# Routing and gather taken from the centred input; norm factor and shift applied behind them; all squares summed with tokens on partitions

### Which function is being tuned?

```python
# first block, feed-forward (four times)
x = x + 0.5 * (silu(rms_norm(x, g) @ w_gate) * (rms_norm(x, g) @ w_up)) @ w_out
# second block, per layer
x = layer_norm(ALPHA * x + mixer(x), ln_g[i, 0], ln_b[i, 0])
f = hier_moe(x, ...)
x = layer_norm(ALPHA * x + f, ln_g[i, 1], ln_b[i, 1])

def hier_moe(x):                       # 4 groups of 4 experts, d_ff 512
    pg = softmax(x @ w_grp + b_grp);  g = argmax(pg)
    le = (x @ w_exp + b_exp)[group g]; top 2 of softmax(le), renormalised
    gate = p(g) * p(expert | g)
    return sum_e gate_e * (silu(x @ w_gate_e) * (x @ w_up_e)) @ w_down_e
```

### What does the change do?

Each of the layer norms ahead of a mixture (0 and 2) now stops at the centred input `xn`. The logits are taken from `xn` times the gain, the product of shift and router weights is put into the bias, and the factor `rstd` is applied to the logits and to the gathered token rows (a scale per partition); the shift is added to the gathered tokens. The residual gets its `rstd` and shift during the first group of experts. Placement copies (`place_t`) and gates are computed between the second and third step of the first group. The mean's first tiles are pre-added by VectorE. In all layer norms and in the feed-forwards the squares are summed with tokens on partitions (a column of 128x1 per token half); root and reciprocal are taken on 128x2, and where a row is needed, `rstd` is put on a diagonal and spread by a matmul of ones.

The diff, cut to its core:

```diff
 class Ffn:
+    def pe_second(self, pe):
+        ...
+        for part in range(2):
+            for kk in range(KD):
+                last = self.pe_half(pe, 1, part, kk)
+                if part == 0 and kk == 6:
+                    self.pe_rows(pe)
+    def pe_rows(self, pe):
+        k, out = self.k, self.ring_bank(2)
+        pe.wait_ge(k.norm_diag, 2 * self.ffn + 2)
+        for t in range(TT):
+            last = pe.matmul(out[:, t * P:(t + 1) * P], k.ones, k.std[:, t * P:(t + 1) * P], ...)
     def pe_sums(self, pe):
-            last = pe.matmul(out, k.ones, k.sq[:, kk], start=kk == 0, stop=kk == KD - 1)
+            for t in range(TT):
+                last = pe.matmul(out[:, t:t + 1], k.sq[:, kk, t * P:(t + 1) * P], k.ones[:, 0:1], ...)
     def dve_root(self, dve):
-        dve.reciprocal(k.rstd[:], k.std[:])
+        dve.reciprocal(k.norm_cols[:, TT:2 * TT], k.norm_cols[:, 0:TT])
+        for t in range(TT):
+            dve.tensor_scalar(k.std[:, t * P:(t + 1) * P], k.ident, k.norm_cols[:, TT + t:TT + t + 1], None, ALU.mult)

 class LayerNorm:
     def pe(self, pe):
+        if self.adds:
+            pe.wait_ge(k.ln_added, self.adds)
+            ...                                   # mean: k.sq[:, 0:2], then k.x[:, 6:8]
+        if self.routes is None:
+            ...                                   # pe_sums by column
+            self.pe_rows(pe)
+            if self.memory:
+                self.memory.pe_turned(pe)
+                self.memory.pe_products(pe)
+            else:
+                k.keep_busy(pe, k.psum[:, 0, :], 12)
+            return
+        for kk in range(KD):
+            last = pe.matmul(out, self.shift(kk).to_broadcast([P, P]), k.w_route[:, self.routes, kk], ...)
+        self.pe_sums(pe, 0)
+        self.pe_sums(pe, 1)
+        self.pe_logits(pe, 0)
+        self.pe_sums(pe, 2)
+        b.filled(self.pe_sums(pe, 3), f"ln_v{i}")
+        for c in (1, 2, 3):
+            last = self.pe_logits(pe, c)
     def act(self, act):
-        if self.memory:
-            act.wait_ge(k.x_ready, 4 * self.before)
-            self.memory.act_turned(act)
         for c in range(3):
             ...                                   # gain and shift of x
+        if self.memory:
+            act.wait_ge(k.x_ready, 4 * self.before)
+            self.memory.act_turned(act)
     def dve(self, dve):
-            self.moe.dve_first(dve, (0, 1))
+            self.moe.dve_first(dve, (1,))         # piece 0 runs in the mixer's end
-            self.moe.dve_first(dve, (2, 3))       # now behind the placement
-        dve.reciprocal(k.rstd[:], k.std[:])
+        self.dve_rstd(dve)                        # 128x2, then the diagonal

 class Moe:
     def pe(self, pe):
-        ...                                       # logits, keep_busy, x0 x2 x1
+        self.pe_x_turned(pe, 0)
+        self.pe_x_turned(pe, 2)
+        self.norm.pe_rows(pe)
+        self.pe_x_turned(pe, 1)
+        self.pe_x_turned(pe, 3)
         ...                                       # ranks, gather
-        ...                                       # place_t, keep_busy 6, gates, keep_busy 4, load_plan
     def pe_slot(self, pe, i, pair, half):
+            if s == 2 and i == 0:
+                self.pe_places(pe)                # gates and place_t
+                pe.wait_ge(sem["places_read"], 4 * self.layer + 4)
     def act_tokens(self, act, gather, c):
-        act.activation(self.x_hi[:, 4 * c:4 * c + 4], ..., ACT.Copy)
+        for n in range(4):
+            ins = act.activation(self.x_hi[:, 4 * c + n], ..., ACT.Identity, bias=self.norm.shift(4 * c + n))
     def dve(self, dve):
         self.dve_route(dve)
+        self.dve_tokens(dve, 0, 0)
+        self.dve_first(dve, (3,))
+        self.dve_tokens(dve, 0, 1)
+        self.dve_gates(dve)
     def dve_slot(self, dve, i, pair, half):
+            if i == 0 and s == 1:
+                self.dve_spread(dve)
+            if i == 0 and 3 <= s < 7:
+                self.norm.dve_scale(dve, s - 3)
```

More of the change, by code:

```diff
@@ L276, in __init__ @@
             "gathered", "xs_hi", "xs_lo", "y_hi", "y_lo", "scattered", "added",
-            "grouped", "shifted", "exped", "placed", "spread", "gates", "planned"))
+            "grouped", "shifted", "exped", "placed", "spread", "gates", "planned", "places", "places_read"))
         self.att_exp, self.att_scaled, self.att_turned, self.att_out = (s("att_" + n) for n in ("exp", "scaled", "turned", "out"))
@@ L284, in __init__ @@
             s("ln_" + n) for n in ("sq", "centred", "rstd", "scaled", "last"))
-        self.layer_norms = 0
+        self.layer_norms = self.ln_adds = 0
+        self.ln_added, self.ln_diag, self.ln_gained_dve, self.ln_gained_act = (
+            s("ln_" + n) for n in ("added", "diag", "gained_dve", "gained_act"))
         self.rope = f32("rope", [P, 2, 2, T])
@@ L682, in pe_gate_up @@
         last.then_inc(k.gu_ready, 1)
+    def pe_second(self, pe):
+        k = self.k
+        pe.wait_ge(k.gu_lo, self.j0 + 2)
+        pe.wait_ge(k.h_ready, self.j0 + 2)
+        for part in range(2):
[3 more added lines that the diff above has]
+                    self.pe_rows(pe)
+        last.then_inc(k.gu_ready, 1)
+    def pe_rows(self, pe):
+        k, out = self.k, self.ring_bank(2)
+        pe.wait_ge(k.norm_diag, 2 * self.ffn + 2)
+        for t in range(TT):
+            last = pe.matmul(out[:, t * P:(t + 1) * P], k.ones, k.std[:, t * P:(t + 1) * P], start=True, stop=True, skip_group_check=True)
+        last.then_inc(k.norm_row, 1)
     def pe_clear(self, pe, bank):
@@ L730, in pe_sums @@
     def pe_sums(self, pe):
-        k, out = self.k, self.ring_bank(2)[:, 0:T]
+        k, out = self.k, self.ring_bank(2)[:, T:T + TT]
         for kk in range(KD):
@@ L734, in pe_sums @@
                 pe.wait_ge(k.norm_sq, 4 * self.norm + kk // 2 + 1)
-            last = pe.matmul(out, k.ones, k.sq[:, kk], start=kk == 0, stop=kk == KD - 1)
+            for t in range(TT):
+                last = pe.matmul(out[:, t:t + 1], k.sq[:, kk, t * P:(t + 1) * P], k.ones[:, 0:1], start=kk == 0 and t == 0,
+                                 stop=kk == KD - 1, skip_group_check=True)
         last.then_inc(k.norm_sum, 1)
@@ L765, in pe @@
             self.pe_very_first(pe)
-        turns, rest = divmod(self.steps - 1, 2)
+        self.pe_second(pe)
+        turns = (self.steps - 2) // 2
         with pe.Fori(0, turns) as i:
             for t in range(2):
[L769 to L774, removed]
+                self.pe_down(pe, t, i * 2 + (self.j0 + t))
+                self.pe_gate_up(pe, t, i * 2 + (self.j0 + t + 2))
+        self.pe_down(pe, (self.steps - 2) % 2, self.j0 + self.steps - 2)
+        pe.wait_ge(k.norm_row_read, self.ffn + 1)
         self.pe_last_down(pe, (self.steps - 1) % 2, self.j0 + self.steps - 1)
@@ L2033, with __init__ @@
 class LayerNorm:
-    def __init__(self, k, row, memory=None):
+    def __init__(self, k, row, memory=None, routes=None):
         self.k, self.row, self.i, self.memory = k, row, k.layer_norms, memory
@@ L2058, in pe @@
         out = b.claim(pe, f"ln_m{i}")[:, 0:T]
-        for kk in range(KD):
[L2060 to L2068, removed]
@@ L2069, in pe @@
-        b.filled(last, f"ln_v{i}")
-        if not self.memory:
-            k.keep_busy(pe, k.psum[:, 0, :], 17)
-        if self.memory:
-            self.memory.pe_turned(pe)
-            self.memory.pe_products(pe)
+        if self.adds:
+            pe.wait_ge(k.ln_added, self.adds)
+            for kk in range(2):
+                pe.matmul(out, k.ones, k.sq[:, kk], start=kk == 0, stop=False)
+            pe.wait_ge(k.x_ready, 4 * self.before)
+            for kk in (KD - 2, KD - 1):
+                last = pe.matmul(out, k.ones, k.x[:, kk], start=False, stop=kk == KD - 1)
+        else:
+            for kk in range(KD):
+                if kk % 2 == 0:
+                    pe.wait_ge(k.x_ready, 4 * (self.before - 1) + (kk // 2 + 1 if self.moe or kk else 2))
+                last = pe.matmul(out, k.ones, k.x[:, kk], start=kk == 0, stop=kk == KD - 1)
@@ new lines, in pe @@
+        b.filled(last, f"ln_m{i}")
+        if self.routes is None:
+            self.sums_to = b.claim(pe, f"ln_v{i}")
+            for c in range(4):
+                last = self.pe_sums(pe, c)
+            b.filled(last, f"ln_v{i}")
+            self.pe_rows(pe)
+            if self.memory:
+                self.memory.pe_turned(pe)
+                self.memory.pe_products(pe)
+            else:
+                k.keep_busy(pe, k.psum[:, 0, :], 12)
+            return
+        pe.wait_ge(k.small_ready, k.small_all)
@@ new lines, in pe @@
+        out = b.claim(pe, f"ln_c{i}")[:, 0:G_N + E_N]
+        for kk in range(KD):
+            last = pe.matmul(out, self.shift(kk).to_broadcast([P, P]), k.w_route[:, self.routes, kk], start=kk == 0, stop=kk == KD - 1)
+        b.filled(last, f"ln_c{i}")
+        self.sums_to = b.claim(pe, f"ln_v{i}")
+        self.logits_to = b.claim(pe, f"ln_lg{i}")
```

(156 more changed lines are left out.)

100 lines of the change are left out of this document (68 added, 32 removed).

### What does the profiler show before the change?

The page is one execution under the profiler, slowest core; times in us unless marked ns, Lnnn a source line. Parts: engine busy times, 40 slices in busy tenths (PEclk is TensorE's granted clock), DMA queues, the critical chain, the costliest instruction groups (busy, mean ns, idle before and its releaser), DMA issues. The chain is left out here.

```text
span 2113.2 us, 34585 instructions
## 1 busy us (share of the span) xinstructions
PE 2044.1 (97%) x14050; PEld 1853.5 (88%) x14050; DVE 1464.0 (69%) x2157; ACT 1114.7 (53%) x1580; POOL 26.3 (1%) x35
## 2 busy tenths in 40 slices
PE   7999999999999999989999989999999889999998
PEld 7999997999999998879999967888888758888886
DVE  5666785666666665576665477788987466888896
ACT  4333733544343445574333456677775455776774
POOL 1000000000000020000000000000000000000000
PEclk9999999999999999999999999999999999999999
DMA  9555322655545543435553532589985514789992
GB/s 310 186 186 184 123 89 92 211 185 186 186 148 185 185 146 100 154 124 189 186 184 124 156 123 100 204 323 368 351 328 207 220 40 160 271 328 337 343 359 93
DMA packets 246671, 421.44 MB, mean 199 GB/s; under 512 B 7716, under 2 KB 135104, under 8 KB 246432
## 3 DMA queue, kind: packets, MB, share of 16 engines
q1 hardware_dynamic: 245632, 418.09, 56.2%
q0 software_dynamic: 544, 1.62, 0.2%
q10 hardware_dynamic: 384, 0.21, 0.1%
HBM read 416.70 MB, written 1.05 MB: 198 GB/s over the span
## 5 line engine op out<-in xcount | busy, mean ns | idle before, releaser
L662 PE MATMUL banks<-x_hi,w_hi 128*128 128x256 f32 x1360 | 385.8, 284 | 0.0
L663 PE MATMUL banks<-x_lo,w_hi 128*128 128x256 f32 x1360 | 384.9, 283 | 0.0
L664 PE MATMUL banks<-x_hi,w_lo 128*128 128x256 f32 x1360 | 384.8, 283 | 0.0
L3318 DVE TENSOR_TENSOR w_lo<-weight_ring,w_hi 128x1024 fp32r<-128x1024 f32 x256 | 300.3, 1220 | 25.4 <-ACT w_hi L3136 16.9
L608 ACT ACTIVATE w_hi<-weight_ring 128x1024 fp32r<-128x1024 f32 x87 | 92.0, 1057 | 419.3 <-PE banks L664 419.2
L624 DVE TENSOR_TENSOR w_lo<-weight_ring,w_hi 128x1024 fp32r<-128x1024 f32 x88 | 107.7, 1224 | 242.4 <-ACT w_hi L608 242.4
L3136 ACT ACTIVATE w_hi<-weight_ring 128x1024 fp32r<-128x1024 f32 x256 | 256.0, 1053 | 36.0 <-PE banks L2966 20.4
L1084 DVE TENSOR_TENSOR pieces<-weight_ring,pieces 128x512 fp32r<-128x512 f32 (+2 forms) x245 | 167.8, 692 | 144.4 <-ACT pieces L1073 141.9
L662 PEld LDWEIGHTS banks<-x_hi,w_hi 128*128 128x128 f32 x1360 | 261.1, 192 | 0.2
L663 PEld LDWEIGHTS banks<-x_lo,w_hi 128*128 128x128 f32 x1360 | 261.1, 192 | 0.1
L664 PEld LDWEIGHTS banks<-x_hi,w_lo 128*128 128x128 f32 x1360 | 261.1, 192 | 0.0
(11 more groups left out here) (406 smaller groups left out, 4079.8 us busy)
## 6 DMA issues: line engine op xcount, KB each, us to landing
weight_ring<-in_ffn_w_in SPq DMA_DIRECT2D x88, 1024.0 KB, 7.6
weight_ring<-in_moe_w_gate SPq DMA_DIRECT2D x64, 1024.0 KB, 6.6
weight_ring<-in_moe_w_up SPq DMA_DIRECT2D x64, 1024.0 KB, 9.0
weight_ring<-in_moe_w_down SPq DMA_DIRECT2D x48, 1024.0 KB, 11.9
weight_ring<-in_ffn_w_out SPq DMA_DIRECT2D x44, 1024.0 KB, 9.8
weight_ring<-in_moe_w_down SPq DMA_DIRECT2D x8, 2048.0 KB, 11.5
weight_ring<-in_hg_w_in SPq DMA_DIRECT2D x12, 1024.0 KB, 8.2
weight_ring<-in_fox_w_in SPq DMA_DIRECT2D x12, 1024.0 KB, 8.4
```

The lines of the kernel that those rows point to most:

```text
L662: pe.matmul(out, w_hi, m_hi, start=start, stop=False, skip_group_check=True)
L663: pe.matmul(out, w_hi, m_lo, start=False, stop=False, skip_group_check=True)
L664: return pe.matmul(out, w_lo, m_hi, start=False, stop=stop, skip_group_check=True)
L3318: dve.tensor_tensor(self.gate_up_piece(s, p, self.w_lo), self.gate_up_piece(s, p), self.gate_up_piece(s, p, self.w_hi.bitcast(F32)), ALU.s ...
```

### How fast was the old version?

| what | before |
|---|---|
| median of the runs | 2118.66 us |
| the profiled execution, its time | 2114.99 us |
| its span in the trace | 2113.2 us |
| TensorE matmul busy | 2044.1 us, 97% |
| VectorE busy | 1464.0 us, 69% |
| ScalarE busy | 1114.7 us, 53% |
| first mixture: first mean matmul to first expert matmul | 1311.33 to 1341.71 us |
| second mixture: the same | 1771.15 to 1800.09 us |

### What was expected?

The prediction took TensorE, 97% busy, to bound the kernel. It summed -9 + 3 + 2.4 + 1 as some 3 to 4 us less, giving 2115 us, range 2106 to 2123; faster 0.45, same 0.35, slower 0.20.

### Faster or slower?

Change in run time: +1.3%.

The changed kernel took 2145.5 us (median of four runs, 2143.3 to 2147.1) against 2118.7 us before: ratio 1.0126, 95% interval 1.0112 to 1.0141. It is 27 us slower where 2115 us was forecast.

A forecast was written before the change was run, and what follows sets the result against it.

The forecast's parts named there:

- Removed filler may let the clock fall for a moment, about 1 us: Heads of the two mixtures, where TensorE only fills in: with filler removed, a brief clock fall costing about 1 us.
- The step that put sums by column as even: Four feed-forwards: 32 passes of about 0.12 us replace 16 in 3.69 us, even; spreading the row adds 0.5 us; about 3 us.
- The third step of the experts: First group of each mixture: less work ahead, so it starts about 5 us and 4 us earlier, 9 us in all.
- The norm with the memory rows: ScalarE does the 3.06 us affine pass ahead of the copies the memory products wait for; products slip by about 2.4 us.
- The last norm: Final layer norm: even, since the shorter reciprocal pays for the diagonal and matmul.
- The rival, VectorE falling behind in the first group's steps: First group's steps: VectorE, with gates, spread and residual scaling added, makes TensorE wait on each; about 2124 us; slower 0.20.
- The prediction's own terms, -9 + 3 + 2.4 + 1: Whole kernel: earlier third steps -9, feed-forwards 3, memory norm 2.4, clock fall 1; stated as some 3 to 4 us less.

### Why was the prediction wrong?

The main cause: summing the squares with one moving column per pass let TensorE's clock fall from 2.4 to 1.2 GHz. With these passes widened from 1 to 128 columns (wide sums), and passes, order and waits left as they were, the kernel took 2119.2 us in place of 2145.5 us: 26 of the 27 us lost. The mean granted clock was 0.977 with the narrow passes and 0.992 with the wide ones. Why a narrow pass brings the clock down was not shown.

**"Removed filler may let the clock fall for a moment, about 1 us" is the step that failed.** It looked for the danger in missing filler, and priced it at 1 us. In the feed-forwards the clock fell where nothing was idle and no filler was taken away: with matmuls and weight loads busy without a gap, the clock stood at 0.50 behind the sums. In the head of the first mixture, where filler was taken away, widening the sums alone, with no filler put back, raised the mean clock from 0.68 to 1.00. Over the whole kernel the time at the lower clock went from about 17 to about 99 us. The Trainium skill ("TensorE: Matmul & The Clock Gate", Part 1) says that the gate follows how busy the engine has been of late, and lists the lower level as that of an idle engine. By the traces, 32 passes of one column, back to back, were followed by the lower level and 32 passes of 128 columns in the same time were not; so an engine that the profile calls busy can still be gated down, and here the measurement goes further than the page.

**The step that put sums by column as even, and the cost of four feed-forwards at about 3 us.** As a count of passes this was about right: with 128 columns the passes took 3.74 us in place of 3.6 to 3.7 us for the row sums. In one trace the kernel with wide sums then stood 0.4 us behind the one before when the first block was done; in a trace of another kernel with the same code up to there it was 8.4 us, with falls of the clock in code that nobody changed, so the 3 us are neither confirmed nor refuted. What the count left out was the speed of what comes next. With the feed-forward part undone alone the kernel took 2134.2 us, 11.3 us less; with it put alone into the kernel before, that one took 13 us more. The step was too low by a factor of about four.

**The third step of the experts was to start 5 us earlier in the first mixture and 4 us in the second, 9 us in all, since less stands ahead of the experts.** The mechanism was right, and so was the size, at full clock. With wide sums the first expert matmul came 19.2 us behind the first mean matmul in place of 30.4 us, and the third step 5.5 and 4.2 us earlier than before. As changed, the head of the first mixture ran at a mean clock of 0.68 and took 27.0 us, and the third step came 2.0 and 3.1 us later than before. The slow clock took back the whole gain.

**What lies behind the third step was taken as unchanged, and it was not.** At full clock it is 2.3 and 2.8 us longer. Adding the shift to the gathered tokens turned one operation of 128x512 into four of 128x128 on ScalarE and again on VectorE, for every half of every group. At the change of group VectorE reaches the next weight split later and TensorE waits up to 1 us at a time. In the kernel with wide sums and with zero matmuls put back between the narrow passes of the mixtures (filler), the single operation put back from the second group on (the shift left out) took it from 2116.9 to 2111.8 us, these stretches from 284.0 and 283.7 us to 281.8 and 281.7 us, and TensorE's waits for VectorE in them from 5.9 to 1.4 us in all. A second cost there, 2.4 and 2.7 us with wide sums, came from the clock again: the gates, 20 passes of 4 columns, now stand right ahead of a full step. With zero matmuls between them it was gone. In the kernel as changed this fall came in the second mixture only.

**The norm with the memory rows: 2.4 us were forecast, since ScalarE's affine pass now stands ahead of the copies that the memory products wait for.** The products began 15.4 us behind the norm's first mean matmul before the change, 16.9 us with wide sums, 17.9 us with filler added in the mixtures, and 19.1 us as changed. The stage with the attention behind it took 1.4, 2.4 and 3.8 us more than the 136.7 us of before. So the size came out as forecast in one kernel, but not by ScalarE's order alone: the copies began 1.5 us later in both kernels with wide sums, and in both the 16 transposes ahead of them fell on a slow clock (3.6 us in place of 2.0 us). No run took ScalarE's order apart by itself. The last norm was even, as forecast (20.7 against 21.0 us).

**The rival, VectorE falling behind in the first group's steps,** was named with 2124 us. Its waits exist, but small: ahead of the third step TensorE waited once for the low half of a weight, 1.0 us in each mixture. In the whole kernel such waits made 5.9 us, against 0.6 us before, most of it at the later groups. It is not what made the kernel slow.

So the ledger of the change at full clock reads: heads and first steps -9.7, groups +5.1, feed-forwards and first attention +0.4, memory norm +1.4, last norm -0.3, together about -3 us. It is put together from the traces of two kernels, the groups from the one with filler and the rest from the one with wide sums alone, and falls of the clock in unchanged code can move it by more than its size. With sums widened and filler put back the runs gave 2116.9 us against 2117.6 us, a ratio of 0.9990 whose interval holds 1. The prediction's own terms, -9 + 3 + 2.4 + 1, add up to -2.6 us and not to the "3 to 4 us less" that it states. That the ledger comes near them is luck, since it rests on other terms: the cost of the groups, 5.1 us, was in no term. Of the loss of 27 us, 26 us are the clock's.

### What carries over to other kernels?

Ahead of a change that puts narrow matmuls in place of wide ones on a full TensorE, do not count passes alone. Narrow passes that are there already show only part of the danger: the kernel before had rows of 16 one-column passes, half as many as the changed feed-forwards, and no fall behind them. Where the weight load sets the pace of the passes, as it did here, moving 128 columns costs no more than moving one: widen the operand and ignore the extra results. When a kernel gets slower with equal busy shares, compare the mean granted clock first and then the spacing of like matmuls; and when an affine term moves behind a gather, count the operations per partition scalar that it needs each time.

### What did the runs show of the hardware?

- 32 float32 passes of 128x128 weights with 1 moving column (fourth feed-forward, 3.63 us) and with 128 (third, 3.74 us) take the same time, 0.12 us a pass, but only the narrow ones were followed by 1.2 GHz, with weight products every 0.21 us in place of 0.12 us.
- Not every row of narrow passes did this. In the kernel before, two norms of the first block have 16 passes of one column in a row, right behind passes of 256 columns, and the clock stayed at 1.00 behind both. The first of them:

```profile
225.12 1.84 PE L474 MATMUL banks<-consts,squares 128*128 128x1 f32 x16
```
```profile
224.00:228.00 4.00, 4.00 (x32) 3.85 (x32) 1.18 (x2) 1.99 (x3) 0.00 (x0) 1.00 0.00 0
```

- 20 passes of 4 columns ahead of an expert step were followed by the lower level in both mixtures of the kernel with wide sums and in the second of the changed kernel, but not in the first, nor in the kernel before, which had zero matmuls on both sides of them; 20 of them with a zero matmul of 256 columns behind every fourth were not. In the heads with wide sums, 24 logit passes of 20 columns in a row between wider ones brought no fall.
- The clock also falls in stretches whose code no kernel here changed. With the same code up to that point, the attention of the first block ran in one trace without and in two with a fall, and the next feed-forward began at 946.5 us and at 951.9 and 952.6 us. The windows view, first of the kernel with wide sums, then of the one with filler in the mixtures:

```profile
858.00:871.00 13.00, 13.00 (x103) 12.52 (x102) 8.05 (x12) 5.46 (x9) 0.00 (x0) 1.00 0.03 4
```
```profile
863.00:876.00 13.00, 13.00 (x89) 12.94 (x89) 5.44 (x9) 4.47 (x8) 0.00 (x0) 0.80 0.00 0
```

This is worth some 6 us between two traces (952.6 - 946.5), and it is why stages were compared by the lengths of their own stretches and not by the ends of the traces. What decides in such a stretch stays open.
